# Mixer's inner roots spread by TensorE, two shared row buffers, a larger weight ring

## What was changed

The inner roots are no longer sent through memory. GpSimd now also splits each of them into two bf16 halves, TensorE spreads them into a PSUM bank (`spread_M`: bank 3 for the convolution part, bank 4 for the attention part), and `mscale` reads the row from the bank. The table in memory with its stores and loads is gone. The rows of `XH`, `NH` and `MEM` (the halo and the memory tokens) are read from the bank as well, without ScalarE's copy. All other rows share a ring of two buffers of 2 KB instead of four fixed ones, and for that some of the outer spreads stand at other slots. The mixer's weight ring grows by what is freed, nearly 4 KB.

```diff
@@ -280,7 +280,7 @@
                     put(last(s, 2 * n + 1) + 2, "store", j, n, s)
             else:
                 ck, k = ("FIN", t, s), sq[3] + (4 if j == 7 else 6)
-                put(sq[3] + 3, "bc", ck)
+                put(k - 1 if j == 7 else k + 1, "bc", ck)
                 for q in range(4):
                     put(k + (q // 2 if j == 7 else 2 + q), "fin", ck, q)
                     put(k + (q // 2 if j == 7 else 3 + q), "store", j, q, s)
@@ -295,7 +295,7 @@
             for s in range(2):
                 ck = ("FN", j + 1, s)
                 if ck != ("FN", 7, 1):
-                    put(u0 - 14, "bc", ck)
+                    put(u0 + 5 if s else u0 - 14, "bc", ck)
                     for q in range(4):
                         i = 4 * s + q
                         put(u0 - 5 + i if i < 2 else xn[i - 2] + 1, "xload", ck, q)
@@ -358,15 +358,11 @@
         put(19 + 8 * c, "ssC", H, c)
     for q in range(4):
         put(38 + 2 * q, "hM", H, q)
-    put(43, "newtonM", H, 1)
-    put(44, "bst", ("M", H, 1))
-    put(46, "bld", ("M", H, 1))
-    put(49, "newtonM", H, 0)
-    put(50, "bst", ("M", H, 0))
-    put(52, "bld", ("M", H, 0))
-    for part in range(2):
+    for part, root, bc in ((1, 43, 46), (0, 49, 52)):
+        put(root, "newtonM", H, part)
+        put(bc, "bcM", H, part)
         for i in range(2):
-            put((55 if part == 0 else 49) + i, "mscale", H, part, i)
+            put(bc + 1 + i, "mscale", H, part, i)
     for d in range(8):
         put(57 + d, "mo", H, d)
     if H < 7:
...
@@ -454,8 +449,7 @@
     sqn = [at(f"sqn{i}", [128, 2, 512], BF16, sq_addr + 2048 * i) for i in range(2)]
     sqm = [at(f"sqm{i}", [128, 4, MEM], BF16, sq_addr + 2048 * i) for i in range(2)]
     sqh = [at(f"sqh{i}", [128, KC, HALO], BF16, sq_addr + 2048 * i) for i in range(2)]
-    rsF = sb("rsF", [128, 2, 512], F32)
-    rsM = sb("rsM", [128, 2, 512], F32)
+    rs = [sb(f"rs{i}", [128, 512], F32) for i in range(2)]
     sg = [sb(f"sg{i}", [128, 512], F32) for i in range(2)]
     uM_addr = room(8192)
     uM = at("uM", [128, KC, 512], BF16, uM_addr)
@@ -497,6 +491,7 @@
     sm = [sb(f"sm{i}", [128, 3, 4], F32) for i in range(16)]
     smb = [sb(f"smb{i}", [128, 2, 4], BF16) for i in range(16)]
     mx = [sb(f"mx{i}", [128, 3, 4], F32) for i in range(4)]
+    mxb = [sb(f"mxb{i}", [128, 2, 4], BF16) for i in range(4)]
     soft = [sb(f"soft{i}", [128, 6, 4], F32) for i in range(4)]
 
     hh = at("hh", [128, KC, HALO], F32, hM_addr)
...
@@ -585,23 +577,18 @@
 
     r_xs, r_sq, r_sg, r_sm, r_tb = Ring(2), Ring(2), Ring(2), Ring(16), Ring(3)
     r_soft, r_pf, r_pb, r_pT = Ring(4), Ring(2), Ring(3), Ring(2)
-    r_rs = {"F0": Ring(1), "F1": Ring(1), "M0": Ring(1), "M1": Ring(1)}
-    r_row, r_bst = {}, Ring(4)
-
-    def rs_place(ck):
-        n = 128 * blocks(ck)
-        if ck[0] in ("FN", "FIN"):
-            return f"F{ck[2]}", rsF[:, ck[2], 0:n]
-        k = ck[2] if ck[0] == "M" else 0 if ck[0] == "N1" else 1
-        return f"M{k}", rsM[:, k, 0:n]
+    r_rs = Ring(2)
+
+    def direct(ck):
+        return ck[0] in ("XH", "NH", "MEM")
 
     for kinds in steps:
         for kind, *a in kinds:
-            if kind in ("bc", "bld"):
-                r_rs[rs_place(a[0])[0]].take(a[0])
-
-    def row_of(nk):
-        return r_row.setdefault(nk, len(r_row))
+            if kind == "bc" and not direct(a[0]):
+                r_rs.take(a[0])
+
+    def root_row(ck):
+        return ps[:, B.of(("bc", ck)), 0:128 * blocks(ck)] if direct(ck) else rs[r_rs.of(ck)][:, :]
 
     def psb(b):
         return ps[:, b, :].bitcast(BF16)
@@ -769,6 +756,20 @@
             m.then_inc(*pe_full.tick(("bank", key), ("smfree", nk)))
 
 
+        def spread_M(H, part):
+
+            key = ("bcM", H, part)
+            b = open_bank(key, 4 - part)
+            t = mxb[2 * (H % 2) + part]
+            for s in seen.need(("halves", ("M", H, part)), ("consts",)):
+                e.wait_ge(*s)
+            for blk in range(4):
+                for i in range(2):
+                    m = e.matmul(ps[:, b, blk * 128:(blk + 1) * 128], lhsT=t[:, i, blk:blk + 1].to_broadcast([128, 128]), rhs=identb,
+                                 start=i == 0, stop=i == 1)
+            m.then_inc(*pe_full.tick(("bank", key), ("mxfree", H, part)))
+
+
         def kx_unit(m):
             wv = tile(tM, ("xk", m // 2), KC, 256)
             b = open_bank(("kx", m), "w")
...
@@ -1056,12 +1059,10 @@
         def spread_out(ck):
 
             key = ("bc", ck)
-            name, dst = rs_place(ck)
-            r_rs[name].take(ck)
-            prev = r_rs[name].prev(ck)
+            prev = r_rs.prev(ck)
             for s in seen.need(("bank", key), ("rsread", prev) if prev is not None else None):
                 e.wait_ge(*s)
-            e.copy(out=dst, in_=ps[:, B.of(key), 0:128 * blocks(ck)]).then_inc(*act_out.tick(("free", key), ("rs", ck)))
+            e.copy(out=rs[r_rs.of(ck)][:, :], in_=ps[:, B.of(key), :]).then_inc(*act_out.tick(("free", key), ("rs", ck)))
 
         def cast(H, q):
 
@@ -1144,7 +1145,7 @@
                 kind, a = step[0], step[1:]
                 if kind == "sq":
                     square(*a)
-                elif kind == "bc":
+                elif kind == "bc" and not direct(*a):
                     spread_out(*a)
                 elif kind == "cast":
                     cast(*a)
@@ -1280,35 +1281,36 @@
 
             src, ready = xn_src(ck, q)
             dst, over = xn_dst(ck, q)
-            name, rs = rs_place(ck)
-            n = src.shape[1]
-            for s in seen.need(*ready, *over, ("rs", ck), ("gcol",)):
+            row, n = root_row(ck), src.shape[1]
+            for s in seen.need(*ready, *over, ("bank", ("bc", ck)) if direct(ck) else ("rs", ck), ("gcol",)):
                 e.wait_ge(*s)
             for i in range(n):
                 g = gain_of(ck) + n * q + i
-                m = e.scalar_tensor_tensor(out=dst[:, i, :], in0=src[:, i, :], scalar=gcol[:, g:g + 1], in1=rs, op0=ALU.mult, op1=ALU.mult)
-                m.then_inc(*dve_norm.tick(*([("u", ck, q), ("xread", ck, q), ("rsread", ck)] if i == n - 1 else [])))
+                m = e.scalar_tensor_tensor(out=dst[:, i, :], in0=src[:, i, :], scalar=gcol[:, g:g + 1], in1=row, op0=ALU.mult, op1=ALU.mult)
+                m.then_inc(*dve_norm.tick(*([("u", ck, q), ("xread", ck, q), ("rsread", ck)] if i == n - 1 else []),
+                                       *([("free", ("bc", ck))] if direct(ck) and i == n - 1 and q == (1 if ck[0] == "MEM" else 0) else [])))
 
         def final(ck, q):
             t, s = ck[1], ck[2]
             j = job_of("f2", t)
-            name, rs = rs_place(ck)
-            dst = pair(hF, q, s)
+            row, dst = root_row(ck), pair(hF, q, s)
             for x in seen.need(("rs", ck), ("sq", ("F", t, s), q)):
                 e.wait_ge(*x)
             for i in range(2):
                 g = GC_FIN + 2 * q + i
-                m = e.scalar_tensor_tensor(out=dst[:, i, :], in0=dst[:, i, :], scalar=gcol[:, g:g + 1], in1=rs, op0=ALU.mult, op1=ALU.mult)
+                m = e.scalar_tensor_tensor(out=dst[:, i, :], in0=dst[:, i, :], scalar=gcol[:, g:g + 1], in1=row, op0=ALU.mult, op1=ALU.mult)
                 m.then_inc(*dve_norm.tick(*([("fin", j, q, s), ("rsread", ck)] if i else [])))
 
         def mscale(H, part, i):
 
-            rs = rsM[:, part, :].rearrange("p (o n) -> p o n", o=1).to_broadcast([128, 2, 512])
+            key = ("bcM", H, part)
+            row = ps[:, B.of(key), :].rearrange("p (o n) -> p o n", o=1).to_broadcast([128, 2, 512])
             t = mixT[:, 4 * part + 2 * i:4 * part + 2 * i + 2, :]
             after = [("yw", H, 2 * i), ("yw", H, 2 * i + 1)] if part else [("aw", H, blk) for blk in range(4)]
-            for s in seen.need(("rs", ("M", H, part)), *after):
-                e.wait_ge(*s)
-            e.tensor_tensor(out=t, in0=t, in1=rs, op=ALU.mult).then_inc(*dve_out.tick(("mw", H, part, i), ("rsread", ("M", H, part))))
+            for s in seen.need(("bank", key), *after):
+                e.wait_ge(*s)
+            e.tensor_tensor(out=t, in0=t, in1=row, op=ALU.mult).then_inc(
+                *dve_out.tick(("mw", H, part, i), *([("free", key)] if i else [])))
 
 
         def tables(i, w, part):
@@ -1573,14 +1575,14 @@
                 elif kind == "ssA":
                     H, blk = a
                     f = mx[2 * (H % 2)]
-                    for s in seen.need(("bank", ("ssA", H, blk)), ("bst", ("M", H - 2, 0))):
+                    for s in seen.need(("bank", ("ssA", H, blk)), ("mxfree", H - 2, 0)):
                         e.wait_ge(*s)
                     e.tensor_copy(out=f[:, 0, blk:blk + 1], in_=ps[:, B.of(("ssA", H, blk)), 0:1]).then_inc(
                         *dve_out.tick(("free", ("ssA", H, blk)), ("ssa", H, blk)))
                 elif kind == "ssC":
                     H, c = a
                     f = mx[2 * (H % 2) + 1]
```

(52 more changed lines are left out.)

## The program it belongs to

```python
def rms_norm(x, gain):
    y = x * lax.rsqrt(jnp.mean(x * x, axis=-1, keepdims=True) + 1e-5)
    return y * gain

h = h + 0.5 * swiglu(rms_norm(h, g_ffn1), w_ffn1_in, w_ffn1_out)      # d_ff 2816
proj = rms_norm(h, g_mix) @ w_mix_in                                  # q, k, v, B, C, xc
attn = sliding_window_attention(rope(q), rope(k), v, sinks)           # 512 wide, window 128
conv = B * causal_depthwise_conv3(C * xc)                             # 512 wide
mixed = concatenate([rms_norm(attn, g_attn_out), rms_norm(conv, g_conv_out)])
h = h + mixed @ w_mix_out
h = h + cross_attention(rms_norm(h, g_xattn), rms_norm(mem, g_mem))   # 4 heads, 256 tokens
h = h + 0.5 * swiglu(rms_norm(h, g_ffn2), w_ffn2_in, w_ffn2_out)
out = rms_norm(h, g_final)
```

## The kernel as it stood

| what | value |
|---|---|
| time, median of 3 | 3060.32 us |
| profiled execution, its own time | 3073.88 us |
| its span, slowest core | 3072.3 us (cores 3000.6 to 3072.3) |
| mean granted TensorE clock by core | 0.944 to 0.952 |
| PE (TensorE matmul) busy | 2671.1 us, 87% |
| DVE (VectorE) busy | 1541.7 us, 50% |
| ACT (ScalarE) busy | 800.3 us, 26% |
| POOL (GpSimd) busy | 345.0 us, 11% |
| DMA moved | 409.44 MB, mean 133 GB/s |
| chain that ended last | PE 70%, DMA 20%, DVE 4%, issue 3% |
| of it the DMA `roots<-mx` | 9% |
| of it the DMA `rsM<-roots` | 2% |
| `roots<-mx`, issue to landing | 25.8 us median, x16 |
| `rsM<-roots`, issue to landing | 9.5 us median, x16 |

### Its profile

The page is one execution under the profiler, slowest core; times in us unless marked ns, Lnnn a source line. Parts: engine busy times, 40 slices in busy tenths (PEclk is TensorE's granted clock), DMA queues, the critical chain, the costliest instruction groups (busy, mean ns, idle before and its releaser), DMA issues.

```text
span 3072.3 us, 45931 instructions; the slowest of 8 cores (3000.6 to 3072.3 us)
## 1 busy us (share of the span) xinstructions
PE 2671.1 (87%) x15180; PEld 1315.3 (43%) x15466; DVE 1541.7 (50%) x3250; ACT 800.3 (26%) x1787; POOL 345.0 (11%) x667
## 2 busy tenths in 40 slices
PE   5999898898779968995999879887997899689997
PEld 2554443444345434542444335333543454344443
DVE  3643564356434744563447435653475556445433
ACT  2232132223222312232323213221232232122111
POOL 1110101111001101111011001010110111001000
PEclk9999999999889988998999989998998999889998
DMA  7878777587867687878479557786577596644652
GB/s 150 142 148 150 164 173 106 107 154 156 106 148 164 103 100 159 184 149 95 94 179 213 75 95 155 147 132 143 134 133 99 125 220 124 70 104 106 159 93 76
DMA packets 170229, 409.44 MB, mean 133 GB/s; under 512 B 22544, under 2 KB 28304, under 8 KB 170000
## 3 DMA queue, kind: packets, MB, share of 16 engines
q0 software_dynamic: 68288, 235.14, 48.2%
q1 hardware_dynamic: 101712, 171.34, 20.6%
HBM read 552.25 MB, written 55.74 MB: 198 GB/s over the span
## 4 chain that ended last, share of the span: by engine, by line
PE 70%; DMA 20%; DVE 4%; issue 3%; POOL 1%; SPq 1%; ACT 0%; another core or an unknown queue 0%; DVEq 0%; POOLq 0%; ACTq 0%
PE ps L699 33%; PE ps L691 29%; DMA roots<-mx 9%; PE ps L943 4%; DMA rsM<-roots 2%; DMA xst<-x 2%; DMA xst<-h 2%; DMA wt<-w_mo 2%; DVE uF L1289 1%; DMA hF<-x 1%; DVE hF L1301 1%; PE ps L754 1%; PE ps L881 1%; DMA vo<-stage 1%; DMA wt<-w_q 1%
## 5 line engine op out<-in xcount | busy, mean ns | idle before, releaser
L699 PE MATMUL ps<-uF,wt 128*128 128x512 bf16 x5476 | 1293.1, 385 | 107.8 <-DVE sg L1234 86.2
L699 PEld LDWEIGHTS ps<-uF,wt 128*128 128x128 bf16 x5632 | 545.8, 99 | 750.2 <-issue 154.5
L691 PE MATMUL ps<-act,wt 128*128 128x512 bf16 x2741 | 635.7, 384 | 58.5 <-DVE hF L1260 54.5
L1040 ACT ACTIVATE sg<-ps 128x512 f32<-128x512 f32 (+1 forms) x374 | 215.9, 578 | 1176.5 <-PE ps L699 1060.5
L691 PEld LDWEIGHTS ps<-act,wt 128*128 128x128 bf16 x2816 | 272.3, 99 | 376.8 <-issue 74.8
L1234 DVE SCALAR_TENSOR_TENSOR sg<-sg,ps 128x512 f32<-128x512 f32 (+1 forms) x374 | 246.9, 660 | 234.6 <-ACT sg L1040 233.0
L1244 DVE TENSOR_TENSOR act<-sg,ps 128x512 bf16<-128x512 f32 x352 | 242.1, 688 | 145.6 <-PE ps L699 123.5
L1260 DVE SCALAR_TENSOR_TENSOR hF<-ps,hF 128x512 f32<-128x512 f32 x256 | 176.1, 689 | 264.9 <-PE ps L691 240.3
L691 PE MATMUL ps<-uM,wt 128*128 128x512 bf16 x990 | 241.1, 384 | 19.3 <-DVE mx L1578 10.7
L943 PE MATMUL ps<-mixT,wt 128*128 128x512 bf16 x504 | 141.6, 423 | 114.9 <-DVE mixT L1311 66.4
L1651 POOL DMA_DIRECT2D wt<-w_ffn_in x176 | 96.3, 552 | 688.2 <-PE ps L691 278.4
(11 more groups left out here) (175 smaller groups left out, 2116.2 us busy)
## 6 DMA issues: line engine op xcount, KB each, us to landing
wt<-w_ffn_in POOLq DMA_DIRECT2D x176, 512.0 KB, 10.4
wt<-w_ffn_out POOLq DMA_DIRECT2D x64, 512.0 KB, 7.8
xst<-h SPq DMA_DIRECT2D x56, 512.0 KB, 12.2
xst<-x SPq DMA_DIRECT2D x48, 512.0 KB, 8.5
hF<-x SPq DMA_DIRECT2D x32, 512.0 KB, 16.0
h<-hF SPq DMA_DIRECT2D x16, 1024.0 KB, 16.0
wt<-w_cx POOLq DMA_DIRECT2D x32, 512.0 KB, 9.5
wt<-w_mo POOLq DMA_DIRECT2D x32, 512.0 KB, 8.1
```

What stands on the lines that cost most here:

```text
L691: m = e.matmul(out, lhsT=a, rhs=b, start=i == 0, stop=i == len(pairs) - 1)
L699: m = e.matmul(out, lhsT=a, rhs=b, start=i == 0, stop=i == len(pairs) - 1)
L1040: e.activation(out=t[:, 0:n], in_=ps[:, B.of(unit), 0:n], func=AF.Tanh, scale=0.5).then_inc(*act_gate.tick(("sg", unit)))
```

## Measured

The kernel now needs 10.2% less time.

The changed kernel took 2755.08 us (median of 4 executions, 2752.88 to 2761.57). The kernel before, run beside it on the same chip, took 3060.32 us (median of 3 executions, 3054.50 to 3090.92). The ratio is 0.898, with a 95% interval of 0.891 to 0.906: the change takes some 10% of the time away, 305 us by the two medians. The prediction was 2835 us with a range of 2780 to 2905, so the right way, and too small by a quarter.

A forecast was written before the change was run, and what follows sets the result against it. TensorE was taken to bound the kernel, standing still around the inner roots: 3060 - 175 (waits) - 45 (clock) - 35 (projection weights) + 14 (spreads) + 16 (their GpSimd waits) = 2835 us, 8 times in 10 between 2780 and 2905.

The forecast's parts named there:

- the gate and up waits: TensorE's 86.2 us of waits at the feed-forward gate and up units, claimed to be only partly due to the late row.
- TensorE's waits around the inner roots: Output projection, gate/up and down units waiting on VectorE's scaling: 207.1 us together, 175 us taken as removed.
- The mechanism as told: In-order VectorE waits 221.2 us for rows at the mixer scaling; feed-forward units, three banks deep, then stop TensorE.
- The clock, 45 us: TensorE's low clock level after some 15 stalls, about 3 us each, claimed to give 45 us back.
- The projection's weights: Output projection's 47.2 us of weight waits; the mixer ring goes from three 4 KB tiles to four, 35 us off.
- The new spreads' cost: 16 added inner-root spreads at 0.89 us, 14 us, plus their waits for GpSimd at 1 us each, 16 us.
- The strongest way to no gain: Spreads in TensorE's order wait for GpSimd before a weight tile's release; loads arrive no earlier: about 3040 us; within 2% 0.04.
- The shared row buffers: Two row buffers shared by the other rows, claimed to cost ScalarE a short wait in the down units; no size.

## Afterwards

### Why the prediction missed the size

The cause of the gain first. The kernel before sent each inner root through a table in memory. By its trace the row was back 26 to 35 us after the root was ready for the convolution part, while VectorE came to it after 10 to 14, and 34 to 53 us for the attention part. In every mixer half TensorE stood still for one of these rows or for both. The change makes the row with TensorE in 0.46 us, and also takes the trip's traffic away and enlarges the weight ring. By runs on the chip, the gain of 305 us has three parts:

| part | how measured | us |
|---|---|---|
| waiting for the row | trip made and waited for by TensorE, 3008, less trip made and not waited for, 2828 | 180 |
| the trip's traffic, and the queue's standing on it | trip made and not waited for, 2828, less the changed kernel, 2755 | 73 |
| the larger weight ring | changed kernel with the old ring, 2807, less 2755 | 52 |
| sum | | 305 |

The ring's part goes by the lower of two times, 2807 and 2831 us. Another pair agrees with it: with the row from memory and the large ring the kernel took 3008 us, and the kernel before took 3051 beside it, 43 more.

The step of the prediction that failed is the size of the waits taken away. It counted 207.1 us of TensorE's waits on VectorE and took only 175 us of them, because "the gate and up waits are not all of this kind". They were. From the trace of the kernel before, VectorE's wait for the row and TensorE's wait at a gate or up unit in one half (start us, us, and in brackets the idle time before and what ended it):

```profile
829.30 2.36 DVE L1311 TENSOR_TENSOR mixT<-mixT,rsM 128x1024 bf16<-128x1024 bf16 x2 [21.43 <-DMA rsM<-roots]
832.40 3.15 PE L699 MATMUL ps<-uF,wt 128*128 128x512 bf16 x7 [20.14 <-DVE sg L1234]
```

Four such waits, one in every second half (20.14, 21.68, 24.24 and 15.26 us), make 81.3 of the 86.2 us of the gate and up units, and each ends about 3 us after VectorE had its row. In the changed kernel 203.4 of the 207.1 us are gone.

Point by point:

- **That TensorE's waits around the inner roots would go: right, and undersized,** 175 us where 203.4 went, as just said.
- **The mechanism as told, VectorE standing at the scaling while the banks fill up: seen in the trace, but not needed.** With VectorE free all the time and only TensorE waiting for the rows before the projection, the kernel took 3008 us, just as with VectorE waiting (3009). The row's lateness against the projection is enough to set the time; VectorE's standing moves part of TensorE's wait ahead to the feed-forward units.
- **What the prediction left out: the trip's traffic.** With the stores and loads put back and no engine waiting for them, the kernel took 2827 to 2828 us, 72 us more than without. With the same traffic and a queue that never stands on an unlanded store it still took 2824 us, so the larger part is the traffic and not that standing. In the kernel before, VectorE waited 38.5 us for activation tiles loaded from `h`, against 9.5 in the changed kernel. How much of this cost was already inside the waits that the prediction counted no run shows; much of it must have been, as the sum below comes out without a term for it.
- **The clock, 45 us: about right.** TensorE's busy time fell by 29.6 us although 16 spreads of 0.46 us, 7 us, were added: about 37 us of faster matmuls by the records. The trace of the kernel before lacks 286 of its 15,466 matmuls, so this is a lower bound. After the one stall that was looked at closely some 2 us were lost, not the 3 taken.
- **The projection's weights, 35 us of 47.2: right in kind, undersized.** The waits went to none, and with the old ring size alone they came back as 36 to 41 us on the eight cores, and the time rose by 52 us or more.
- **The new spreads' cost, 14 and 16 us: oversized.** The 0.89 us that it went by were two outer spreads, 16 matmuls; one takes 8. They add 7 us, and not one of them waits for GpSimd. The old spreads' waits for it even fell, from 28.0 to 13.7 us. The 30 us on this side of the sum are nearly all error.
- **The strongest way to no gain, that spreads wait for a GpSimd held by a weight tile:** didn't happen, by those same waits. The shared row buffers cost nothing that can be seen.

Four misses of size point the same way: 28 us on the feed-forward and projection waits (203.4 less 175), 12 on the weights (47.2 less 35), 23 on the spreads (30 less 7) and 14 on the outer spreads' wait for GpSimd. Together they are 77 us, nearly the distance of 80 from 2835 to 2755; with the measured sizes and the clock's 45 us kept the sum is 3060 - 203 - 45 - 47 + 7 - 14 = 2758 us. The runs say the same in other terms: the trip through memory with all that hung on it was worth 253 us (3008 less 2755) where the sum had 175 + 45 - 14 - 16 = 190, and the ring 52 where it had 35. On the other side of the ledger, 25 us of TensorE's idle time that went (289.9 less 264.9) belong to none of the waits named; part of them may be gaps left by the missing records, and they stay unexplained.

### What to carry to other kernels

Before a group of waits is discounted, look in the trace at what the engine waited for that released each: here four long waits that bore another name ended 3 us behind the late row. And when a transfer goes, its effect on the neighbours' transfers goes too. A value that has to get from one partition layout to another in the middle of a dense matmul stream is cheap by a matmul against the identity (0.46 us here) and dear through memory (26 to 53 us here, in 4-byte pieces). A ring whose size is just below one consumer's set of tiles costs a wait at each use, and a few KB found elsewhere can be worth more than they look.

### What the hardware showed unexpectedly

- Sixteen stores of 2 KB in 4-byte pieces and fourteen broadcast loads, 3.7 MB of that queue's 170.8, cost 60 to 70 us of time with nobody waiting for their rows (2824 us against 2755; 60 by the ratios to the kernel before, 0.918 against 0.898). The weight loads' packets, the same in number and bytes, took 1414 us of the 16 engines' time instead of 1324 (1409 to 1488 in the traces with the trip, 1313 and 1324 in the two without), and the activation tiles landed after 13.6 us instead of 7.1.
- A 2 KB store took 14.0 to 28.2 us from issue to landing, median 25.8, in the kernel before: longer than most loads of 512 KB.
- A root held back 20 us before its store was in memory 38 us after it was ready; in the run that stored it at once it was there after 36, as the store took 36 us instead of 18. The cause of that is open.
- TensorE's granted clock was 0.55 during a stall of 22 us and 0.79 over the 10 us after. The price after a stall, about 2 us, is small beside the stall.
